# A decoder layer's attention blocks on TensorE: turned probabilities, scores and values grouped in every second slot

## What was changed

In each even slot TensorE now does, in this order: the turn of unit U-3, the scores of U and U+1, the values of units U-6 and U-5, and the turn of unit U-2. In odd slots it does none of these. ScalarE copies both turned units out in the even slot. Values come one slot later, and so do `round_o` and `rest_o`, which take the finished pair out of bank 7; the loop has one more slot at its end. The operations and their sizes are the same.

```diff
-        ITERATIONS = [(p, s) for p in range(N_PAIRS + 1) for s in range(SLOTS)] + [(N_PAIRS + 1, s) for s in range(5)]
+        ITERATIONS = [(p, s) for p in range(N_PAIRS + 1) for s in range(SLOTS)] + [(N_PAIRS + 1, s) for s in range(6)]
...
-                if 0 <= U - 2 < N_UNITS:
-                    turn_probs(U - 2)
-                if 0 <= U < N_UNITS and U % 2 == 0:
-                    if U == 0:
-                        pe.wait_ge(idx_relu, 24)
-                    scores(U)
-                if 0 <= U - 5 < N_UNITS and U % 2:
-                    values(U - 5)
+                if U % 2 == 0:
+                    if 0 <= U - 3 < N_UNITS:
+                        turn_probs(U - 3)
+                    if 0 <= U < N_UNITS:
+                        if U == 0:
+                            pe.wait_ge(idx_relu, 24)
+                        scores(U)
+                    if 0 <= U - 6 < N_UNITS:
+                        values(U - 6)
+                    if 0 <= U - 2 < N_UNITS:
+                        turn_probs(U - 2)
...
-                if 0 <= U - 2 < N_UNITS:
-                    store_pt(U - 2)
+                if U % 2 == 0:
+                    for u in (U - 3, U - 2):
+                        if 0 <= u < N_UNITS:
+                            store_pt(u)
                 if 0 <= U - 1 < N_UNITS:
                     probs(U - 1)
                 if 0 <= U < N_UNITS:
                     exps(U)
-                if s == 3 and p >= 2:
+                if s == 4 and p >= 2:
                     round_o(p - 2)
...
-                if s == 4 and p >= 2:
+                if s == 5 and p >= 2:
                     rest_o(p - 2)
```

## The computation

```python
def sparse_attend(q, k_sel, v_sel, qpos, sel):          # mixer A: top 128 keys of each query, ALiBi
    logits = jnp.einsum('bthd,btkhd->bhtk', q, k_sel).astype(jnp.float32) * (HEAD_DIM ** -0.5)
    dist = (qpos[None, :, None] - sel).astype(jnp.float32)
    logits = logits - alibi_slopes()[None, :, None, None] * dist[:, None]
    logits = jnp.where((dist >= 0)[:, None], logits, MASK_VALUE)
    p = jax.nn.softmax(logits, axis=-1).astype(v_sel.dtype)
    return jnp.einsum('bhtk,btkhd->bthd', p, v_sel)

def forget_attend(q, k, v, Fq, Fk, qpos, kpos):         # mixer B: forget gates
    logits = jnp.einsum('bthd,bshd->bhts', q, k).astype(jnp.float32) * (HEAD_DIM ** -0.5)
    logits = logits + (jnp.transpose(Fq, (0, 2, 1))[:, :, :, None] - jnp.transpose(Fk, (0, 2, 1))[:, :, None, :])
    logits = jnp.where((kpos[None, :] <= qpos[:, None])[None, None], logits, MASK_VALUE)
    p = jax.nn.softmax(logits, axis=-1).astype(v.dtype)
    return jnp.einsum('bhts,bshd->bthd', p, v)
```

## The kernel as it stood

| | |
|---|---|
| time, median of 3 | 951.53 us (951.21 to 955.5) |
| the profiled execution's own time | 950.35 us |
| its span in the trace | 948.5 us |
| mean granted TensorE clock | 0.994 |
| busy TensorE, matmul | 928.5 us (98%) |
| busy VectorE | 494.1 us (52%) |
| busy ScalarE | 396.2 us (42%) |
| busy GpSimd | 140.7 us (15%) |

### Profiler output for the unedited kernel

One profiled execution on the slowest core, in us unless ns is written; L12 is line 12 of the kernel. 1 busy time (PEld: TensorE's weight loads), 2 busy tenths in 40 slices (PEclk: granted clock), 3 DMA queues, 4 the chain that ended last, 5 costly groups with the idle time before them and its releaser, 6 DMA issues.

```text
span 948.5 us, 19876 instructions
## 1 busy us (share of the span) xinstructions
PE 928.5 (98%) x7554; PEld 852.3 (90%) x7554; DVE 494.1 (52%) x1178; ACT 396.2 (42%) x829; POOL 140.7 (15%) x140
## 2 busy tenths in 40 slices
PE   8999999999999999999999999999999999999997
PEld 7797678787878878997799999999999999999997
DVE  3654678873646797731167576444333344443332
ACT  3354556654756766333233344344211133441111
POOL 4100223222236664200000000000000000000000
PEclk9999999999999999999999999999999999999999
DMA  9648655345325563967233512333323333322212
GB/s 320 212 126 238 188 193 178 91 146 187 106 63 163 166 183 117 294 214 226 76 90 89 157 47 63 88 92 89 89 88 88 91 92 98 96 89 89 88 45 91
DMA packets 176233, 124.54 MB, mean 131 GB/s; under 512 B 14739, under 2 KB 152019, under 8 KB 176164
## 3 DMA queue, kind: packets, MB, share of 16 engines
q1 hardware_dynamic: 176034, 123.50, 43.2%
q10 hardware_dynamic: 130, 0.10, 0.0%
HBM read 116.99 MB, written 6.59 MB: 130 GB/s over the span
## 4 chain that ended last, share of the span: by engine, by line
PE 85%; DVE 5%; issue 4%; ACT 2%; DMA 1%; POOL 1%; SPq 0%; POOLq 0%; ACTq 0%; DVEq 0%
PE bank L975 24%; PE bank L976 23%; PE bank L977 23%; PE bank L1086 2%; PE bank L1063 2%; PE bank L1042 2%; PE bank L1072 2%; PE bank L881 2%; DMA vbuf<-in_cache_v_a 1%; PE bank L1104 1%; PE bank L899 1%; PE bank L1048 1%; PE bank L1127 1%; DVE sel L2006 1%; PE bank L1117 1%
## 5 line engine op out<-in xcount | busy, mean ns | idle before, releaser
L975 PE MATMUL bank<-h_hi,w_hi 128*128 128x256 f32 (+1 forms) x1232 | 359.6, 292 | 1.2 <-issue 0.6
L976 PE MATMUL bank<-h_lo,w_hi 128*128 128x256 f32 (+1 forms) x1232 | 350.2, 284 | 0.0
L977 PE MATMUL bank<-h_hi,w_lo 128*128 128x256 f32 (+1 forms) x1232 | 349.5, 284 | 0.0
L975 PEld LDWEIGHTS bank<-h_hi,w_hi 128*128 128x128 f32 x1232 | 234.2, 190 | 23.7 <-issue 18.9
L976 PEld LDWEIGHTS bank<-h_lo,w_hi 128*128 128x128 f32 x1232 | 234.1, 190 | 0.0
L977 PEld LDWEIGHTS bank<-h_hi,w_lo 128*128 128x128 f32 x1232 | 233.6, 190 | 0.0
L975 PE MATMUL bank<-u_hi,w_hi 128*128 128x264 f32 (+1 forms) x512 | 145.2, 284 | 0.0
L976 PE MATMUL bank<-u_lo,w_hi 128*128 128x264 f32 (+1 forms) x512 | 144.9, 283 | 0.0
L977 PE MATMUL bank<-u_hi,w_lo 128*128 128x264 f32 (+1 forms) x512 | 144.8, 283 | 0.0
L2423 DVE TENSOR_TENSOR w_lo<-raw,w_hi 128x1024 fp32r<-128x1024 f32 x58 | 71.1, 1226 | 132.9 <-ACT w_hi L1762 132.9
L1762 ACT ACTIVATE w_hi<-raw 128x1024 fp32r<-128x1024 f32 x58 | 61.3, 1057 | 139.8 <-PE bank L977 139.8
(11 more groups left out here) (328 smaller groups left out, 1379.0 us busy)
## 6 DMA issues: line engine op xcount, KB each, us to landing
raw<-in_w_in SPq DMA_DIRECT2D x44, 512.0 KB, 4.2
part<-in_w_ada SPq DMA_DIRECT2D x32, 512.0 KB, 5.4
raw<-in_w_up SPq DMA_DIRECT2D x32, 512.0 KB, 4.1
raw<-in_w_down SPq DMA_DIRECT2D x32, 512.0 KB, 4.1
ada<-in_w_ada SPq DMA_DIRECT2D x4, 2048.0 KB, 13.7
kv<-in_cache_k_b SPq DMA_DIRECT2D x16, 256.0 KB, 4.1
qbc<-q_d SPq DMA_DIRECT2D x16, 256.0 KB, 4.5
kv<-in_cache_k_a SPq DMA_DIRECT2D x16, 256.0 KB, 4.4
```

The lines of the kernel that those rows point to most:

```text
L975: mm(out, hi[:, k, :], x_h, start=first and k == ks[0], stop=False)
L976: mm(out, hi[:, k, :], x_l, start=False, stop=False)
L977: end = mm(out, lo[:, k, :], x_h, start=False, stop=last and k == ks[-1])
```

## On the chip

Slower: a run takes 0.65% more time than it did.

The changed kernel takes 958.07 us (median of 9 runs) against 952.23 us (9 runs of the kernel before beside them): ratio 1.0065, 95% interval 1.0051 to 1.0079. It is slower by about 6 us; 948.0 was predicted. The profiled execution spans 956.2 us against 948.5.

What follows compares the result with a forecast made beforehand. The prediction took TensorE, busy 98% of the span, to bound the kernel. Emptied odd slots (2.0 us) and less waiting of turns (1.5 us) summed to 3.5 us off, 951.5 to 948.0 us, with a range of 943.5 to 952.5.

Steps and rivals of the forecast that it cites:

- TensorE bounds the kernel, so fewer changes of kind are time saved.: TensorE in the pair steps: 18 of 32 odd slots run from projection to projection, 0.11 us each, 2.0 us gone.
- the prediction took as even: Changes of kind inside TensorE's blocks: they only move from odd block to even one, so no net gain or loss.
- Odd units have a slot more, which frees 1.5 us of waiting.: Turns' waits before their weight loads, 5.0 us in six places: odd units' extra slot should free about 1.5 us.
- Scores and values between the two turns cover the copy out of the single bank.: Even slots: the second turn needs the bank copied out; scores and values between take over 1 us, covering the copy.
- The way to the other side that was named: ScalarE's even slots: exponentials 1.5 us later; 0.3 us reaching TensorE in each of 32 loses 9.6 us; slower: 0.12.
- the 3.5 us set against it: TensorE's summed gain: 2.0 us from emptied odd slots plus 1.5 us of turns' waits, set against 9.6 us lost.
- The tail does not move.: After the pair steps: the last values stand behind the same projection half as before, so no change.

## Afterwards

### Why the prediction was wrong

The prediction was 948.0 us (943.5 to 952.5); the kernel took 958.07, ratio 1.0065 (1.0051 to 1.0079) to the kernel before. The main cause of the loss: **TensorE's waits for other engines grew by 11.3 us (6.6 to 17.9 in the list of waits from 100 to 400 us), while the grouping saved 5 to 6 us of changes between kinds of matmuls.** Two sources of the waits are shown by taking them away. First, the turns and values of the odd slots had covered round trips to other engines. Second, ScalarE stands idle for the second turn of an even slot in front of work that the others need. With the first taken away for the modulation turn alone the kernel took 2.9 us less, with the second 3.6 us less, each to within some 2 us. With both it took 953.17 us, 5.4 us less, and the same as the kernel before within its interval (1.0008, 0.9996 to 1.0020). The granted clock is no rival: it was 0.992 to 0.995 in the runs of the changed kernel, and 0.990 to 0.996 in those of the kernel before.

Step by step:

- **"TensorE bounds the kernel, so fewer changes of kind are time saved."** Right in direction. It was put at 2.0 us (18 empty odd slots at 0.11 us, by which the second projection matmul follows late on the first), and was 5 to 6. The missed part is the distance from the last matmul of a group to the next group, which the prediction took as even. For a regular pair of slots these went with the odd block: projection to turn 0.12 us, turn to values 0.20, values to projection 0.20. In their place came values to turn 0.20 and turn to projection 0.03 (26 times). The way out of the scores is no part of it: 0.20, 0.30, 0.41 or 0.52 us for scores 128 to 512 wide, to the projection before and to the values after. Of the Trainium skill, the page "TensorEngine Tiling (Array Packing)", section "Key Properties", says that changing the tiling mode drains TensorE. The traces agree as far as they go: the values use tiles of 128 x 64 and the start behind them comes 0.20 us later, while a turn and the projection both use 128 x 128 and are 0.03 us apart.
- **"Odd units have a slot more, which frees 1.5 us of waiting."** This is the step that failed. It looked at the turns' own waits only, which had been 5.0 us ahead of their weight loads. The one wait of that kind that was listed for the matmuls, 0.8 us, did go, and a new one of 1.9 us in 4 places for the first copy of the slot came; ahead of the turns' weight loads it became 8.1 us in 32 places. In place of 1.5 us less waiting there were 11.3 us more. The step did not ask what else the moved work had been doing where it stood. In the kernel before, this was the odd slot of a modulation step (start us, duration us; the bracket holds idle time and its releaser):

```profile
268.22 1.06 PE L1042 MATMUL bank<-part,cond_p 128*32 128x512 f32 x8
269.21 0.33 PE L1072 MATMUL bank<-ident,lg 128*128 128x128 f32 x1
269.35 0.60 ACT L1585 ACTIVATE mod_row<-bank 128x512 f32<-128x512 f32 x1 [0.57 <-PE bank L1042]
269.47 1.10 PE L1086 MATMUL bank<-p_t,v_tok 128*64 128x128 f32 x16
270.50 1.06 PE L1048 MATMUL bank<-fold_p,mod_row 128*128 128x9 f32 x8
```

  The product (L1042) ends, ScalarE copies its bank, and meanwhile TensorE does a turn and sixteen value matmuls; when it comes to the modulation turn the copy is there. After the change the same slot is:

```profile
275.69 1.06 PE L1042 MATMUL bank<-part,cond_p 128*32 128x512 f32 x8
276.82 0.60 ACT L1588 ACTIVATE mod_row<-bank 128x512 f32<-128x512 f32 x1 [0.57 <-PE bank L1042]
277.47 1.06 PE L1048 MATMUL bank<-fold_p,mod_row 128*128 128x9 f32 x8 [0.72 <-ACT mod_row L1588]
```

  Nothing is left in between, and TensorE idles 0.72 us, seven times in all, 5.0 us. The kernel before already had one such place (0.7 us, in the first pair's slot 1, where no unit had reached its turn yet): the price was readable ahead of the change. With the product put ahead of the projection half in the changed kernel this wait was gone and the time fell by 2.9 us; the same edit in the kernel before moved nothing (1.0000, 0.9986 to 1.0014). With the values alone back in the odd slots the wait was 1.4 us again.

  Even the 0.8 us that did go were not won. The projection behind that odd slot needs the low part of its weights, which GpSimd makes late because it waits for VectorE (L2197, after the change L2202). Before and after:

```profile
182.91 2.36 POOL L834 TENSOR_TENSOR w_lo<-raw,w_hi 128x1024 fp32r<-128x1024 f32 x1 [15.57 <-DVE fdiag L2197]
...
187.88 2.37 POOL L834 TENSOR_TENSOR w_lo<-raw,w_hi 128x1024 fp32r<-128x1024 f32 x1 [16.11 <-DVE fdiag L2202]
...
190.32 0.19 PEld L975 LDWEIGHTS bank<-h_hi,w_hi 128*128 128x128 f32 x1 [1.40 <-issue]
```

  In both kernels the projection's first weight load follows 0.07 us after the end of this instruction (at 185.34 us before). Before, the turn's own wait, the turn and the values filled the time up to it; after, the slot is empty and TensorE idles 1.2 us. With the values back in the odd slots it idled 0.4 us there.
- **"Scores and values between the two turns cover the copy out of the single bank."** Nearly right: 1.9 us in 4 places. With the values left in the odd slots, so that only the scores stood between the turns, it was 6.1 us in 14 places, and the kernel took 955.45 us.
- **The way to the other side that was named: ScalarE's exponentials come about 1.5 us later in even slots, 957.6 us if 0.3 us of it reaches TensorE in each.** The mechanism was there and was given too small a chance. One slot after the change shows the chain:

```profile
283.32 0.39 ACT L1545 ACTIVATE p_t<-bank 128x256 f32<-128x256 f32 x1 [1.96 <-PE bank L1072]
283.60 0.50 ACT L1538 ACTIVATE lg<-lg,stat 128x256 f32<-128x256 f32 x1
284.00 0.60 ACT L1532 ACTIVATE lg<-lg,stat 128x384 f32<-128x384 f32 x1
...
284.73 0.16 DVE L2052 RECIPROCAL stat<-stat 128x1 f32<-128x1 f32 x1 [1.95 <-ACT lg L1532]
...
285.21 0.69 DVE L2079 TENSOR_TENSOR o_lo<-bank,o_hi 128x512 fp32r<-128x512 f32 x1 [0.32 <-ACT o_hi L1574]
...
285.82 0.68 DVE L2066 TENSOR_TENSOR tok<-bank,rs 128x512 f32<-128x512 f32 x1
...
286.55 0.66 PE L1117 MATMUL bank<-ident,tok 128*128 128x128 f32 x4 [0.42 <-DVE tok L2066]
```

  ScalarE waits 1.96 us for the second turn, though VectorE had finished the logits for its exponentials at 282.8 us; VectorE waits 1.95 us for the exponentials; its normalize comes late, and TensorE waits for it. With the second copy moved behind everything else in ScalarE's slot the wait fell from 40.2 to 2.5 us and the time by 3.6 us, 0.11 us for each of 32 even slots. So this loss was about a third of what had been charged for it (9.6 us). That 957.6 lies next to the measured 958.07 is luck: the saving was larger than the 3.5 us set against it, and the loss had other parts, the modulation rows, which nobody had charged, and the waits that stay open.
- **"The tail does not move."** Right: 554.7 us from the first sample-row product to the end before, 553.8 after.

What stays open: with both moves (modulation product earlier, second copy last) the list of waits still holds 12.8 us, against 17.9 in the changed kernel and 6.6 before, so the kernel is not faster than the one before, as the saving by itself would make it. Of the rest, 1.5 us is the modulation product waiting for its weights, which is the price of that edit; the others are for k (5.5), the one bank (1.9), side transposes (1.9), logits (0.8) and the 1.2 us for the low part of the weights. Putting VectorE's `rest_o` behind the normalize as well took 1.1 us from the wait for k and gave 1.8 to that for the logits. Whether another order keeps the saving was not tried.

### What to carry to other kernels

Before moving work on the bounding engine, list the in-order neighbours that it separates: if a request to another engine stands ahead of it and the answer is used behind it, the moved work was the cover, and its going costs the round trip each time (here 0.72 us, seven times). A group of similar work on one engine is also a burst for the engine that serves it; place the server's last piece of the burst behind what others wait for, or it stands idle in front of them (here 40.2 us idle, and 3.6 us of the kernel's time). And price a change of kind by the distances between starts across the boundary, into the group and out of it, rather than by the first slow instruction alone.

### What was not expected of the hardware

What it costs to come back to the projection depends on what stood before it. From the last turn (128 x 128 transposes) to the projection's first matmul it is 0.03 us and from there to the second 0.20 in the median, together 0.23, where two steps inside the projection take 0.24: the return costs nothing. From the last of the values (128 x 64 tiles) it is 0.20 and 0.22, together 0.43. Leaving the scores (64-row tiles) takes 0.20 to 0.52 us by their width alone, and it is the same to the projection and to the values. So ending a mixed block with the transposes was the cheap way out of it here.
